# Routing, first output parts, early tiles and the last gather group of a two-block transformer, rearranged

## What was changed

VectorE computes the tokens' low parts in one fused step for each of four banks, straight from the accumulators; GpSimd no longer does it, and ScalarE no longer writes the unrounded tokens. Two banks come after the one-hot step and two after the table. The first picks are made before the ranking, and both together before the table. The first products of the gather need only two banks, and the banks that it writes are taken in another order. In the first layer the first three weight tiles and the first four modulation tiles are asked for alternately. The second half of the first output tile is split earlier on ScalarE and on VectorE. In the last group of rows, the last row has a signal of its own, three rows are weighed ahead of it, and 13 filling products precede them; fillers elsewhere go from 14 to 18 and from 4 to 6.

```diff
+def load_signal(i):
+    return (i // ROWS + (i == T - 1)) % LOADS
...
-                for j in range(SLOTS):
-                    ...
-                    block1_tile(l, j)
-                if l >= 1:
-                    sp.wait_ge(x_added, l * ADDS1)
-                for n in range(first, first + ADA_SLOTS):
-                    ada_tile(n)
+                if l == 0:
+                    for j in range(SLOTS):
+                        block1_tile(l, j)
+                        for n in range(first + ADA_STEP * j, min(first + ADA_STEP * (j + 1), first + ADA_SLOTS)):
+                            ada_tile(n)
+                else:
+                    ...
...
-                for i, b in enumerate((0, 2, 1, 3)):
-                    pool.wait_ge(tok_hi, l * 4 + i + 1)
-                    nc.gpsimd.tensor_tensor(XTOK[1][:, b * 512:(b + 1) * 512], TOKENS[:, b * 512:(b + 1) * 512],
-                                            XTOK[0][:, b * 512:(b + 1) * 512].bitcast(F32), ALU.subtract)
-                pool.drain().then_inc(pool_made, 1)
...
-                keep_going(lin[0], 14)
+                keep_going(lin[0], 18)
...
-                keep_going(lin[1], 4)
-                pe.wait_ge(pool_made, 4 * l + 5)
-                pe.wait_ge(picks_ready, l * 2 + 1)
+                keep_going(lin[1], 6)
+                pe.wait_ge(picks_ready, l * 3 + 1)
                 for k in range(KC):
                     if k == 7:
                         pe.wait_ge(gather_out, l * KC + 1)
+                    elif k == 4:
+                        pe.wait_ge(picks_ready, l * 3 + 2)
...
+                    parts = ((0, ROWS),) if g < GROUPS - 1 else ((0, ROWS - 1), (ROWS - 1, ROWS))
+                    for a, b in parts:
+                        i = ROWS * g + b - 1
+                        pe.wait_ge(rows_loaded[load_signal(i)], loads_until(l, i) * 16)
+                        for half in range(2):
+                            for c in range(a, b):
+                                last = mm(acc[BAND * c:BAND * (c + 1), 2 * th + half, :], ...)
...
+                    if g == GROUPS - 1:
+                        keep_going(wide_bank[0], 13)
                     weigh(g)
...
+                    if j == IN_T - 1:
+                        high_of(J_OUT[0], 1)
                     A(dst, unit1(l, j)[:, :].rearrange("p (c t) -> p c t", c=2), func).then_inc(lin_free, 1)
...
-                high_of(J_OUT[0], 1)
                 root_table()
...
-                    A(TOKENS[:, c], acc[:, b, :], ACT.Identity, scale=TOK_RSTD[:, b // 2:b // 2 + 1])
-                    act.drain()
-                    A(XTOK[0][:, c], TOKENS[:, c], ACT.Copy).then_inc(tok_hi, 1)
+                    A(XTOK[0][:, b * 512:(b + 1) * 512], acc[:, b, :], ACT.Identity, scale=TOK_RSTD[:, b // 2:b // 2 + 1])\
+                        .then_inc(tok_hi, 1)
...
                 low_of(J_OUT[0], 0)
+                low_of(J_OUT[0], 1)
                 moved(UN_POOL + 3)
...
-                low_of(J_OUT[0], 1)
                 bo = par(par1, COL1, "b_out")
...
                 dve.drain().then_inc(onehot_ready, 1)
+                def token_lows(banks):
+                    for i in banks:
+                        b = (0, 2, 1, 3)[i]
+                        dve.wait_ge(tok_hi, l * 4 + i + 1)
+                        STT(XTOK[1][:, b * 512:(b + 1) * 512], acc[:, b, :], TOK_RSTD[:, b // 2:b // 2 + 1],
+                            XTOK[0][:, b * 512:(b + 1) * 512].bitcast(F32), ALU.mult, ALU.subtract)
+                token_lows((0, 1))
...
                 V.tensor_reduce(pos.rearrange("p q h -> p (q h)"), at.rearrange("p q h e -> p (q h) e"), AX.X, ALU.add)
+                dve.drain()
+                for th in range(TH):
+                    TS(PICK[:, 0, th, :], iota[:, :], pos[:, 0, th:th + 1], None, ALU.is_equal)
                 dve.wait_ge(counted, l * 3 + 2)
...
                 TS(PERM, iota[0:NE, 0:NE], RANKING[:, 1:2], None, ALU.is_equal).then_inc(perm_ready, 1)
                 for th in range(TH):
-                    TS(PICK[:, 0, th, :], iota[:, :], pos[:, 0, th:th + 1], None, ALU.is_equal)
+                    STT(PICKS[:, th, :], iota[:, :], pos[:, 1, th:th + 1], PICK[:, 0, th, :], ALU.is_equal, ALU.add)
+                dve.drain().then_inc(picks_ready, 1)
                 dve.wait_ge(counted, l * 3 + 3)
                 V.tensor_copy(table[:, EXPERT_AT:EXPERT_AT + NE], PLACES_OUT[:, NE:2 * NE]).then_inc(ranked, 1)
                 V.tensor_copy(places, PLACES_OUT)
-                dve.drain()
-                for th in range(TH):
-                    STT(PICKS[:, th, :], iota[:, :], pos[:, 1, th:th + 1], PICK[:, 0, th, :], ALU.is_equal, ALU.add)
+                token_lows((2, 3))
                 dve.drain().then_inc(picks_ready, 1)
```

## The computation

```python
def first_block(...):                      # DEPTH = 2
    for l in range(DEPTH):
        mod = silu(c) @ w_ada[l] + b_ada[l]
        sh1, sc1, g1, sh2, sc2, g2 = jnp.split(mod, 6, axis=-1)
        h = modulate(rms_norm(x, mixer_norm_g[l]), sh1, sc1)
        proj = h @ w_in[l]
        y_a = conformer_conv_branch(u_conv, ..., w_conv_out[l], b_conv_out[l])
        y_b = pool_branch(u_pool, pool_w[l], pool_scale[l])
        x = x + g1 * ((gate_a * y_a + gate_b * y_b) @ w_out[l])
        h2 = modulate(rms_norm(x, ffn_norm_g[l]), sh2, sc2)
        x = x + g2 * hierarchical_moe(h2, ...)   # 32 experts, top 2 of one group
    return rms_norm(x, final_norm_g)

def second_block(...):                     # DEPTH = 2
    for l in range(DEPTH):
        h = layer_norm_2(ALPHA * h + token_mixer(h, ...), ...)
        h = layer_norm_2(ALPHA * h + peer_ffn(h, ...), ...)

def peer_ffn(...):                         # for each token: 8 heads x 16 rows
    act = gelu(einsum('cd,ced->ce', xc, expert_u[ic]))
    return einsum('ce,ced->cd', gc * act, expert_v[ic])
```

## The kernel as it stood

| what | value |
| --- | --- |
| median of 3 runs | 2709.52 us (2709.52 to 2717.14) |
| profiled execution: its time, its span | 2716.32 us, 2714.5 us |
| mean granted TensorE clock | 0.985 |
| busy: TensorE products / VectorE / ScalarE / GpSimd | 94% / 54% / 31% / 21% |
| DMA | 756.49 MB, mean 279 GB/s; expert stretches up to 421 GB/s |
| longest step of the chain between 600 and 1114 us | 17.23 us of products; next, 15.71 us of waiting for an expert tile, at 795.13 |
| last layer norm's first step | starts at 2704.04 us |

### One profiled run, no edit

The page is one execution under the profiler, slowest core; times in us unless marked ns, Lnnn a source line. Parts: engine busy times, 40 slices in busy tenths (PEclk is TensorE's granted clock), DMA queues, the critical chain, the costliest instruction groups (busy, mean ns, idle before and its releaser), DMA issues.

```text
span 2714.5 us, 42398 instructions
## 1 busy us (share of the span) xinstructions
PE 2538.3 (94%) x15648; PEld 1818.7 (67%) x15648; DVE 1475.1 (54%) x3938; ACT 854.3 (31%) x1242; POOL 583.3 (21%) x660
## 2 busy tenths in 40 slices
PE   7999999999999999999999978789999999997887
PEld 5784444787444697988888544449798888854443
DVE  3853222785222465599865443445659987544443
ACT  3232111333111355555565000015545556500000
POOL 0210000121000200000011777741000000077774
PEclk9999999998999999999999999999999999999999
DMA  9827999842999732455565999984255556599998
GB/s 405 350 93 323 420 392 400 341 164 118 421 388 402 279 141 94 171 188 190 194 224 194 398 409 409 409 318 152 79 180 185 192 186 226 186 382 408 409 409 319
DMA packets 141528, 756.49 MB, mean 279 GB/s; under 512 B 15856, under 2 KB 15856, under 8 KB 82352
## 3 DMA queue, kind: packets, MB, share of 16 engines
q1 hardware_dynamic: 66960, 483.43, 46.2%
q0 software_dynamic: 73968, 269.29, 25.2%
q10 hardware_dynamic: 432, 1.60, 0.2%
HBM read 753.21 MB, written 1.05 MB: 278 GB/s over the span
## 4 chain that ended last, share of the span: by engine, by line
PE 50%; POOL 12%; DMA 7%; issue 6%; DVE 2%; ACT 1%; DVEq 0%; SPq 0%; ACTq 0%; POOLq 0%
PE acc L1377 12%; PE acc L1385 6%; PE duo L1377 6%; PE lin L811 6%; PE lin L1105 4%; POOL slot L710 4%; POOL ada_home L710 3%; PE duo L1385 3%; PE duo L1137 2%; DMA rows_own<-values,par 2%; POOL rows_early L710 2%; PE duo L811 2%; POOL rows_own L710 2%; PE acc L811 2%; DMA rows_early<-values,par 2%
## 5 line engine op out<-in xcount | busy, mean ns | idle before, releaser
L1495 ACT ACTIVATE w_hi<-slot 128x1024 fp32r<-128x1024 f32 x400 | 421.7, 1059 | 832.8 <-issue 484.3
L1907 DVE TENSOR_TENSOR w_lo<-slot,w_hi 128x1024 fp32r<-128x1024 f32 x400 | 492.4, 1232 | 264.9 <-ACT w_hi L1495 241.8
L1377 PE MATMUL acc<-x_parts,w_hi 128*128 128x512 f32 x1376 | 345.3, 393 | 0.0
L1377 PEld LDWEIGHTS acc<-x_parts,w_hi 128*128 128x128 f32 x1376 | 247.4, 189 | 44.5
L710 POOL DMA_INDIRECT rows_own<-values,par x62 | 61.4, 990 | 919.2 <-DVEq L2556 896.9
L1426 PE MATMUL duo<-arena,hots 128*128 128x128 f32 x1024 | 249.4, 398 | 0.0
L2569 DVE SCALAR_TENSOR_TENSOR duo<-iota,keysT,duo 128x128 f32<-128x128 f32 x512 | 148.7, 353 | 136.1 <-PE duo L1426 136.1
L1105 PE MATMUL lin<-arena 128*32 128x512 f32 (+2 forms) x912 | 221.5, 595 | 0.0
L2562 DVE TENSOR_SCALAR hots<-lin,row_of 128x512 f32<-128x512 f32 x128 | 95.9, 751 | 217.8 <-PE lin L1416 215.2
L710 POOL DMA_INDIRECT slot<-values,par x180 | 168.7, 937 | 194.3 <-DVE w_lo L1907 139.8
L1426 PEld LDWEIGHTS duo<-arena,hots 128*128 128x128 f32 x1024 | 196.7, 203 | 9.6 <-issue 1.7
(11 more groups left out here) (425 smaller groups left out, 4084.8 us busy)
## 6 DMA issues: line engine op xcount, KB each, us to landing
slot<-wstream SPq DMA_DIRECT2D x220, 1024.0 KB, 4.8
arena<-w_moe SPq DMA_DIRECT2D x136, 1024.0 KB, 12.9
arena<-w_ada SPq DMA_DIRECT2D x48, 1024.0 KB, 8.7
slot<-w_moe SPq DMA_DIRECT2D x28, 1024.0 KB, 15.2
ada_home<-w_moe SPq DMA_DIRECT2D x28, 1024.0 KB, 13.2
slot<-values,par POOLq DMA_INDIRECT x180
ada_home<-values,par POOLq DMA_INDIRECT x120
rows_early<-values,par POOLq DMA_INDIRECT x90
```

The costliest lines, as they stand in the source:

```text
L1377: last = mm(both.rearrange("p (q t) -> p q t", q=2), hi[:, k * P:(k + 1) * P], x_parts[:, :, k, :], start=(k == 0), stop=False)
L1495: A(w_hi[c % 2][:, :], slot[j % SLOTS][:, (c % 2) * HALF:(c % 2 + 1) * HALF], ACT.Copy)\
L1907: TT(w_lo[c % 2][:, :], slot[j % SLOTS][:, (c % 2) * HALF:(c % 2 + 1) * HALF], w_hi[c % 2][:, :].bitcast(F32), ALU.subtract).then_inc(slot ...
```

## Forecast, written ahead of the run

TensorE or the weight stream was taken to stand on the path in each of four stretches; 3 + 6 + 1.9 + 4 = about 15 us, 2709.5 to 2694.5. Predicted 2695 us, range 2687 to 2704.

## Timing with the edit

The edit saved 0.67% of the run time.

The changed kernel takes 2693.75 us (median of 4, 2691.82 to 2695.18) beside 2711.35 us of the kernel before (2709.52 to 2717.14): ratio 0.9933, interval 0.992 to 0.9947. It is 17.6 us faster; 2695 us with a range of 2687 to 2704 was predicted. The profiled execution took 2691.82 us, that of before 2716.32 us, so the two traces differ by 7 us more than the medians do.

The account below looks back on a forecast made before the run.

Parts of the forecast that it names:

- the routing's term: Routing, before the expert table: low parts leave GpSimd, so counting starts some 2 us earlier; 1.5 us a layer, 3 in all.
- the earlier picks: Routing: picks placed before ranking give back about 0.6 us of the gain.
- The 15.7 us: Expert stretch: one wait of 15.7 us for a weight tile, while weights stream at up to 421 GB/s.
- the sum of 15 us: Whole kernel: 3 + 6 + 1.9 + 4 = about 15 us gained, 2709.5 to 2694.5.
- First output parts: Second conv tile: earlier splitting hides a 2.49 us wait and keeps the clock, less 1.06 us; 3 a layer, 6 in all.
- Early tiles: Early tiles: the wait of 1.94 us for the second modulation tile should go; 1.9 us.
- Last group: Last group of rows: three rows done ahead and the clock kept, against 3.14 us idle; 2 us a layer, 4 in all.
- The strongest way to slower: Routing: 4.5 us of VectorE work ahead of the table, fillers overrun; 6 us a layer lost, 2715 us; slower 0.05.

## Afterwards

### Why the prediction was right, and where its sum was not

**The main cause.** The kernel went from 2711.35 to 2693.75 us (ratio 0.9933, 0.992 to 0.9947) above all because GpSimd no longer subtracts while VectorE ranks, so that counting, the first products that need VectorE's marks of each token's expert, starts 3.0 and 3.7 us earlier after the router sums in the two layers. With four subtractions of the same size added to GpSimd again, their result used by nobody, counting started 3.0 and 2.8 us later, and the kernel took 2703.1 us and by the ratios lost 9.2 of the 18.2 us gained; with the whole routing put back it lost 10.8, the same within the uncertainty of some 5 us. The 9.2 us are not all GpSimd's hold on VectorE, though: with the subtractions added, the stretch from the router sums to the first expert products took 25.4 and 24.2 us instead of 18.9 and 20.4, and 4.5 of these 10.3 us come behind the start of counting, at a lower granted clock, which came there in kernels without GpSimd's work too. The trace shows the hold: while GpSimd's row lasts, several of VectorE's steps of 2 to 64 columns take 0.9 to 1.3 us instead of 0.14 to 0.25, and the first counting product starts 6.8 us after the tokens are turned instead of 3.8 (first layer). In every traced execution with the new routing this stretch took 3.4 to 4.6 us, and with the old routing, or with GpSimd busy, 5.7 to 6.8. The Trainium skill, page "SBUF — State Buffer", section "Who interferes with whom", states that VectorE and GpSimd share a pair of ports as an exclusive lock, held for a whole instruction; the trace agrees, since one subtraction takes 1.27 us, and a held step about as long.

**The step that failed: the routing's term.** The prediction gave it 1.5 us a layer. It took 18 fillers to end 2 us before the old start of counting, took 0.6 us off for the earlier picks, and then counted only what the expert table gained, because it held the following expert stretch to be bound by the weight stream that the table starts. Three things were off. First, counting started 3.0 us earlier after the router sums in the first layer, 3.7 in the second. The 2 us were read from a layer in which TensorE's turning of the tokens, ahead of the fillers, took 3.45 us:

```profile
646.29 3.45 PE L1027 MATMUL acc<-ident,xT 128*128 128x128 f32 x16
```

In the trace of the changed kernel it took 1.92 us, and the fillers ended sooner. In five other stretches with the same routing (both layers with the output parts put back late, without and with a filled wait, and the first layer with the new routing alone) the turning took 2.75 to 3.6 us, and counting started 7.4 us after the router sums, 2.0 earlier than the 9.4 of the layer that was read: there the forecast was right. Second, the earlier picks do delay the ranking, by 0.8 us, near the 0.6 forecast: the third count's products, which need the ranking, waited 1.04 us for it in the kernel before and 1.86 in the changed one (first layer).

```profile
215.45 0.63 PE L1052 MATMUL lin<-arena 32*128 32x32 f32 x2 [1.04 <-DVE arena L2133]
```

```profile
208.57 0.40 PE L1057 MATMUL lin<-arena 32*128 32x32 f32 x2 [1.86 <-DVE arena L2156]
```

But what lies behind the table got shorter too, by 3.5 and 1.6 us, and the sum put that at nothing: the picks are ready sooner (from the third count to the first gather product went 3.05 us before and 1.68 after), and from counting on the granted clock was 1.00 and 0.88 instead of 0.69. The table itself came 2.7 and 3.7 us earlier. Third, the table does not set the expert stretch: it took 249.2 to 251.2 us in every kernel that was run, from its first products to its last, whenever those started. TensorE's products fill it: in the kernel before (first row) and the changed one (second row), second layer, they take 247.7 of 249.7 and 247.8 of 250.6 us.

```profile
671.99:921.65 249.66, 247.66 (x1289) 113.02 (x1287) 57.07 (x169) 37.23 (x62) 0.00 (x0) 0.99 0.97 403
652.89:903.44 250.55, 247.82 (x1289) 113.36 (x1287) 57.05 (x169) 37.22 (x62) 0.00 (x0) 0.99 0.98 404
```

The 15.7 us that the prediction took for a wait is the step of a weight tile's transfer in the chain of work; TensorE itself idled 1.0 us for that tile in both kernels. The step moved with the products. Kernel before:

```profile
795.13 15.71 DMA arena<-w_moe
```

Changed kernel, 19.1 us earlier, as much as the first expert products, where the table came 17.5 us earlier:

```profile
776.03 15.64 DMA arena<-w_moe
```

So all that the routing gains up to the first expert products is worth its time, less 0.9 us at the second layer's end: 6.2 and 5.3 us in the two traces, against 1.5 each. With the new routing alone, 5.2 us were gained.

That the sum of 15 us came out near the 17.6 measured is in part luck. By the two traces the routing gave 11.5 us where the sum has 3, and the other three parts 11.0 where it has 11.9; and the traced executions lie 7 us further apart than the medians.

**What stays open: the clock in the routing.** The new routing, the same code each time, took 18.9 and 20.4 us in the changed kernel, four times 23.4 to 23.7 us with the output parts put back late (without and with a filled wait), and 23.3 and 20.5 us when it was put alone into the kernel before: granted clocks of 1.00, 0.92, and 0.92 in the three short stretches and 0.78 in the five long ones. The old one took 25.1 to 25.8 us at 0.74 to 0.80. At 1.00 TensorE runs at 2.4 GHz, and what falls below comes from stretches at 1.2 GHz. Averaged over these stretches, 22.2 against 25.2 us, the gain is 3.1 us a layer; whether the 18.9 and 20.4 us of the changed kernel's profiled execution are typical of it, one trace can't tell; its four executions lie within 3.4 us of each other. Nor do the parts add up: the new routing alone gained 5.2 us, all else without it 7.3 (2703.5 us, ratio 0.9973), both together 18.2 by the ratios; the missing 5.7 us are about the uncertainty of three ratios. One reason was tried, that TensorE's idle wait for the second convolution tile brings the low clock into the routing 40 us later: with this wait filled, the routing of the traced execution still ran 23.7 us at 0.78, so it does not hold there; that execution was the longest of four, and the others were not traced. What decides where the low clock falls was not found. Part of what it costs is seen: in the five long stretches the 18 fillers ended, and counting started, 1.8 to 2.1 us after VectorE's marks were ready, and the six fillers held the gather 1.9 us after its picks were ready. That more fillers hold the clock is not shown either: with 14 and 4 instead of 18 and 6 the kernel took 2697.4 us, 3.3 more by the ratios and inside the uncertainty, and its 21.4 and 21.1 us in the routing lie among those of the others.

**First output parts: right in mechanism and about in size.** Predicted were 6 us for both layers, from a wait of 2.49 us, slow products behind it and 1.06 us of price. The traces give 1.6 and 3.6 us; the wait is gone, 16 products went from 5.41 to 3.62 us. Over all traces this stretch took 48.8 us six times and 50.5 twice with the parts early, and 50.5 to 52.4 with the parts late and the wait unfilled. The price was 2.4 us in the first layer, where the products behind the longer wait also ran slower, and 0.95 in the second. With these parts put back late, the kernel took 2703.0 us, 8.1 more by the ratios, of which its own stretch shows 3.6; the rest lies in the routing behind it, at the lower clock.

**Early tiles: right.** Predicted 1.9 us for a wait of 1.94; the products of the first split tile came 2.2 us earlier, and the 2.2 us held until the pooling, 108 us later. No run had these tiles put back alone.

**Last group: right in time, wrong in mechanism.** Predicted 2 us a layer from three rows done ahead and a kept clock. The traces give 1.9 and 1.7. But the three rows did not go ahead: all products start when the 13 fillers end, the last row's 0.18 us behind the others, and no wait for it shows. What is gained in the traces is mostly the pace: products of 0.6 us instead of 0.8 to 1.14, once the idle 3.15 us is filled. No run had the fillers without the split, so this is read from the traces alone.

**The strongest way to slower came only in part.** It was that VectorE's low parts and earlier picks land ahead of the expert table and the fillers overrun their waits. The low parts take 1.41 us for two banks, and the first two run within TensorE's counting; the earlier picks delay the ranking by 0.8 us. The fillers overran by 0.4 us at most in the traced execution of the changed kernel, and by 1.8 to 2.1 us where the clock was low.

### What to carry to other kernels

Look at VectorE's smallest steps in the timeline: where their like differ by a microsecond, see whether GpSimd is busy beside them, and if the work fits on VectorE, even as 2.8 us more of it, move it there. Before a gain is cut down by a later bound, check that the later stretch really starts from what you think starts it: here it kept its length and moved with its first product, not with its table. And where one trace shows a granted clock of 1.0 in a stretch of small products, compare several executions before its gain is booked; a filler in an idle wait may earn its time by the pace of the products behind it, but at the low clock the same fillers run longer and can hold the products that they were to help.

### What the runs showed of the hardware that was not expected

A GpSimd subtraction of 128 x 512 (1.27 us with two inputs, 1.04 us with one tile as both) holds VectorE steps of as little as 128 x 2 (1.07 us in the kernel before, second layer) for about its own length, while the MAX8 and index searches between them kept 0.2 us. And one code in one execution, the new routing added alone to the kernel before, took 23.3 us in its first layer and 20.4 in its second, at granted clocks of 0.78 and 0.92.
